# Statistics matmuls on tiles that VectorE has added in pairs

### What does this kernel compute?

```python
u = _causal_dwconv(u, conf_dw_w[l]) + conf_dw_b[l]        # width 31, 512 channels
u = silu(_layernorm(u, conf_ln_g[l], conf_ln_b[l]))       # mean and variance over 512 channels
y_a = u @ conf_w_out[l] + conf_b_out[l]
...
x = x + gt1[:, None, :] * ((ga * y_a + gb * y_b) @ w_o[l])
h2 = _modulate(_rmsnorm(x, norm2_g[l]), sh2, sc2)         # mean of squares over 1024 channels
gu = h2 @ w_gu[l]
...
x = x + gt2[:, None, :] * ffn
return _rmsnorm(x, final_g)
```

### What was edited?

In the convolution, VectorE adds neighbouring float32 tiles into one bf16 tile in place of the casts, and adds the neighbouring bf16 squares; two tiles each go to the statistics matmuls in place of four. In the second norm, VectorE adds the squares of tiles m-1 and m (m odd), behind the next unit's update of x, and four sums per column block go to the statistics matmuls in place of eight. With the filler, the remaining statistics matmuls come after its second unit, not after its first. The final norm stays as it was.

```diff
         def norm_pipe(pieces, order, unit, mode, filler=None, pops=1, lag=2):
             t = NT_N
-            left = [KD] * len(pieces)
-            reds, tasks = [], []
+            pair = mode != "final"
+            NS = KD // 2 if pair else KD
+            left = [NS] * len(pieces)
+            reds, adds, tasks = [], [], []
...
-                first, last = left[pi] == KD, left[pi] == 1
+                first, last = left[pi] == NS, left[pi] == 1
...
+            def add_pairs():
+                while adds:
+                    m, pi = adds.pop(0)
+                    s, n = (pi % 2) * 8 + m, pieces[pi][2]
+                    TT(t.sq[s][:, 0:n], t.sq[s - 1][:, 0:n], t.sq[s][:, 0:n], ALU.add, [t.B_sq[s - 1], t.B_sq[s]], [t.B_sq[s]])
+                    reds.append((m, pi))
+
             for (m, pi) in order:
                 unit(m, pieces[pi])
-                if len(reds) >= (lag if pieces[pi][2] == TU else lag + 1):
+                if len(reds) >= (1 if pair else lag if pieces[pi][2] == TU else lag + 1):
                     red(*reds.pop(0))
+                add_pairs()
                 sq(m, pi)
-                reds.append((m, pi))
+                if pair:
+                    if m % 2 == 1:
+                        adds.append((m, pi))
+                else:
+                    reds.append((m, pi))
                 pop(pops)
...
                 def after():
                     state["u"] += 1
-                    if state["u"] == 1:
+                    add_pairs()
+                    if state["u"] == 2:
                         while reds:
                             red(*reds.pop(0))
...
                     ACT(csq[:, j * TU:(j + 1) * TU], bank[b], AF.Square, [B_bank[b], B_vec], [B_csq[j]], bias=vcol(C_DWB + j))
-                    sch.op("dve", lambda e, j=j: e.tensor_copy(out=cbf[:, j * TU:(j + 1) * TU], in_=c32[:, j * TU:(j + 1) * TU]),
-                           reads=[B_c32[j]], writes=[B_cbf[j]])
+                    if j % 2 == 1:
+                        TT(cbf[:, j * TU:(j + 1) * TU], c32[:, (j - 1) * TU:j * TU], c32[:, j * TU:(j + 1) * TU], ALU.add,
+                           [B_c32[j - 1], B_c32[j]], [B_cbf[j]])
+                        TT(csq[:, j * TU:(j + 1) * TU], csq[:, (j - 1) * TU:j * TU], csq[:, j * TU:(j + 1) * TU], ALU.add,
+                           [B_csq[j - 1], B_csq[j]], [B_csq[j]])
...
-                        MM(bb, [(ones_c, src[:, j * TU:(j + 1) * TU]) for j in range(4)], list(B_src) + [B_cst])
+                        MM(bb, [(ones_c, src[:, j * TU:(j + 1) * TU]) for j in (1, 3)], [B_src[1], B_src[3], B_cst])
```

### Where does the old version spend its time?

How to read it: one execution, slowest core, us unless ns; L and a number is a source line. 1 busy time by engine, 2 the same in 40 slices (tenths; PEclk the granted TensorE clock), 3 DMA queues, 4 the chain that set the end, 5 groups by cost and what they waited for, 6 DMA issues and landing times.

```text
span 941.4 us, 13253 instructions; the slowest of 8 cores (936.0 to 941.4 us)
## 1 busy us (share of the span) xinstructions
PE 892.4 (95%) x4476; PEld 404.3 (43%) x4476; DVE 465.7 (49%) x697; ACT 315.5 (34%) x485; POOL 44.8 (5%) x71
## 2 busy tenths in 40 slices
PE   3589999999999999999999999999999999999994
PEld 0133444444444444444444444444444444444453
DVE  3845645676656566646542221462224522235587
ACT  3554766555522222237741111101110011110264
POOL 0000000000000000000110000000000000000022
PEclk9689999999999999999999999999999999999997
DMA  8984389250647725284007112240122211110046
GB/s 258 285 212 124 84 152 176 58 102 23 179 117 252 214 91 157 68 197 117 0 1 135 34 34 46 45 78 5 31 45 45 45 34 34 34 34 1 1 155 204
DMA packets 29156, 91.94 MB, mean 98 GB/s; under 512 B 3233, under 2 KB 13729, under 8 KB 24866
## 3 DMA queue, kind: packets, MB, share of 16 engines
q1 hardware_dynamic: 23474, 59.13, 20.3%
q0 software_dynamic: 5184, 31.57, 19.0%
q10 hardware_dynamic: 432, 0.39, 0.1%
HBM read 105.73 MB, written 8.39 MB: 121 GB/s over the span
## 4 chain that ended last, share of the span: by engine, by line
PE 88%; DMA 5%; DVE 2%; ACT 2%; issue 1%; SPq 1%; DVEq 0%; ACTq 0%
PE ps L349 67%; PE ps L957 16%; DMA arena<-wada 5%; PE ps L647 3%; ACT arena L328 1%; PE ps L510 1%; DVE arena L335 1%; DVE arena L331 1%; ACT L328 1%; SPq L418 1%; PE ps L584 0%; PE ps L442 0%; SPq L364 0%; DVEq L139 0%; DVE arena L459 0%
## 5 line engine op out<-in xcount | busy, mean ns | idle before, releaser
L349 PE MATMUL ps<-arena 128*128 128x512 bf16 (+1 forms) x3044 | 671.3, 382 | 7.0 <-ACT arena L328 4.2
L349 PEld LDWEIGHTS ps<-arena 128*128 128x128 bf16 (+1 forms) x3044 | 299.2, 98 | 371.5 <-issue 17.2
L331 DVE TENSOR_TENSOR arena<-ps,arena 128x512 bf16<-128x512 f32 (+1 forms) x156 | 107.7, 691 | 309.5 <-PE ps L349 226.4
L335 DVE SCALAR_TENSOR_TENSOR arena<-ps,arena 128x512 f32<-128x512 f32 (+2 forms) x216 | 156.4, 729 | 94.9 <-PE ps L957 42.8
L328 ACT ACTIVATE arena<-arena 128x512 bf16<-128x512 f32 (+4 forms) x224 | 138.0, 649 | 166.5 <-DVE arena L335 92.1
L328 ACT ACTIVATE arena<-ps 128x512 f32<-128x512 f32 x110 | 65.2, 594 | 301.8 <-PE ps L349 301.4
L957 PE MATMUL ps<-arena 128*128 128x512 bf16 (+1 forms) x752 | 159.1, 368 | 0.0
L328 ACT ACTIVATE arena<-ps,arena 128x512 f32<-128x512 f32 (+1 forms) x125 | 81.9, 687 | 129.3 <-PE ps L349 118.2
L957 PEld LDWEIGHTS ps<-arena 128*128 128x128 bf16 x752 | 74.0, 99 | 79.5
L331 DVE TENSOR_TENSOR arena<-arena 128x512 f32<-128x512 f32 (+3 forms) x138 | 90.8, 678 | 29.1 <-ACT arena L328 15.9
L338 DVE SCALAR_TENSOR_TENSOR arena<-arena 128x1024 f32<-128x1024 f32 x48 | 58.0, 1220 | 9.6 <-DMA arena<-wada 8.7
(11 more groups left out here) (19 smaller groups left out, 46.5 us busy)
## 6 DMA issues: line engine op xcount, KB each, us to landing
arena<-wada SPq DMA_DIRECT2D x48, 512.0 KB, 6.5
arena<-w POOLq DMA_DIRECT2D x21, 1024.0 KB, 9.7
arena<-arena SPq DMA_DIRECT2D x64, 130.0 KB, 2.8
arena<-xc SPq DMA_DIRECT2D x8, 1024.0 KB, 9.9
arena<-xc SPq DMA_DIRECT2D x4, 2048.0 KB, 16.2
arena<-wd POOLq DMA_DIRECT2D x8, 768.0 KB, 6.8
outT<-arena SPq DMA_DIRECT2D x24, 256.0 KB, 2.6
arena<-w POOLq DMA_DIRECT2D x6, 512.0 KB, 9.9
```

The lines of the kernel that those rows point to most:

```text
L331: sch.op(eng, lambda e: e.tensor_tensor(out=out, in0=in0, in1=in1, op=op), reads=reads, writes=writes)
L335: sch.op("dve", lambda e: e.scalar_tensor_tensor(out=out, in0=in0, scalar=scalar, in1=in1, op0=op0, op1=op1), reads=reads, writes=writes)
L349: fns.append(lambda e, lt=lt, rh=rh, i=i: e.matmul(bank[b], lhsT=lt, rhs=rh, start=(i == 0), stop=(i == n - 1)))
```

### How fast was the old version?

| | |
|---|---|
| time, median of 3 runs | 940.73 us (940.08 to 943.42) |
| the profiled execution | 942.92 us, span 941.4 us |
| cores | 936.0 to 941.4 us |
| TensorE busy | 892.4 us, 95%, 4476 matmuls |
| VectorE busy | 465.7 us, 49%, 697 instructions |
| ScalarE busy | 315.5 us, 34%, 485 instructions |
| the chain that ended last | TensorE 88%, DMA 5%, VectorE 2%, ScalarE 2% |

### What happened to the run time?

New time over old: 0.9956, so close to no change.

The kernel takes 937.37 us (median; 936.03 to 938.26) against 941.09 us for the kernel before, measured beside it. The ratio is 0.9956 (95% interval 0.9945 to 0.9966): about 4.1 us off, with 3.2 to 5.2 inside the interval, where 6.4 were forecast. On the scale of the first measurement that is 940.73 x 0.9956 = 936.6 us, inside the range that was given (the 937.37 us themselves lie just above it); the gain, 0.44%, stayed under the half per cent that was thought likely.

The account below looks back on a forecast made before the run. The prediction took TensorE as the bound in the convolution and second norm: 32 matmuls at 0.216 us, 6.9 us off, made 933.8 us; half a microsecond allowed for waits, forecast 934.3 us, 8 times in 10 between 932.5 and 937.0.

Parts of the forecast that it names:

- the range that was given: Whole kernel: predicted to take between 932.5 and 937.0 us, 8 times in 10.
- the half per cent that was thought likely: Whole kernel: faster by over 0.5%, chance 0.85; within 0.5%, 0.13; slower, 0.02.
- 32 matmuls at 0.216 us: Statistics matmuls: sixteen fewer in the convolution, sixteen in the second norm, TensorE time saved in full, 6.9 us off.
- The allowance for waits: Statistics matmuls waiting on late additions, above all where ScalarE is held by logarithm and table loads: half a microsecond in all.
- 3.54 of 3.67 us used for two units: Second norm: VectorE's two units with an addition cost at most 3.54 us against TensorE's 3.67 us, fitting barely.
- The way to the other side: Second norm: VectorE falls behind, sixteen statistics matmuls each wait 0.68 us, 10.9 us; kernel about 945 us; no separate chance.
- the additions were ready when the statistics matmuls came: Convolution: statistics come two matmul groups (3.5 us) later, leaving room for the square and two additions.

### Why was the prediction right in its direction and too high in the gain?

**What bounds the kernel.** The prediction took TensorE as the bound because it was busy for all of each slice, and counted 32 matmuls at 0.216 us, 6.9 us. For 28 of them, 6.0 us, that held: the convolution's first three rounds lost 2.6 us, what 12 matmuls cost, and the sixteen of the second norm were worth 16 x 0.216 = 3.45 us: with their one wait out of the way the stretch from the last convolution matmul to the first of the down projection took 386.0 us against 389.4 before.

**Where a full TensorE was not the bound.** The four matmuls of the convolution's last round gave nothing. Behind that round come units of the second mixer's short convolution, in which VectorE and ScalarE pass each product to and fro. The last product frees the bank that the next stage, the gates, waits for; it starts 28.74 us after the first matmul behind the convolution in the kernel before, in the change with eight tiny VectorE writes put in front of everything, and in the change with the last round's matmuls put back, whatever TensorE saves. TensorE ran on through its free banks, looked full, and then had to wait. In the kernel before, it would have wanted that bank 136 matmuls after 212.24 us, at 241.57, and the product ended at 240.98 + 0.69 = 241.67 us; the weights for the matmul into that bank were loaded at 241.78 us:

```profile
241.78 2.29 PEld L349 LDWEIGHTS ps<-arena 128*128 128x128 bf16 x12 [0.51 <-issue]
```

So TensorE was already 0.2 us ahead of the chain, and a busy share of 100% could not show that nothing was left to win. With and without the four matmuls (0.86 us), both times without the 0.4 us stop told below, the stretch up to the down projection took the same 387.2 us.

**The allowance for waits was the term that was mis-sized.** The prediction allowed half a microsecond in all for waits; by the time marks 6.9 - 4.5 = 2.4 us were lost, 0.9 of them in the four matmuls just told. The second norm's one late addition alone cost 1.4 us: when the first column block's logarithm and exponential are made, VectorE stands still for 2.24 us in front of the multiplication that needs them, and the next update of x and the addition come behind it. The prediction had named ScalarE's logarithm and table load as the place, but not that VectorE's program order puts a waiting instruction ahead of the addition. With every statistics matmul of the second norm issued two units later this wait went, and the stretch took 386.0 us against 387.6.

**Whether VectorE is too full.** It is not. The prediction bounded an addition by 0.68 us and found 3.54 of 3.67 us used for two units; a bf16 addition took 0.42 us, so it is 2 x 1.43 + 0.42 = 3.28 us. The way to the other side, each of sixteen matmuls waiting a whole addition, did not come: one waited. In the convolution the additions were ready when the statistics matmuls came, as forecast; with additions or with casts, VectorE's chain behind them took 28.74 us.

**A stop that no one put there.** With the change VectorE started an instruction of that same chain some 0.4 us late (29.10 in place of 28.74 us), and TensorE's idle time at the gates was 1.3 us. With eight tiny writes at the start, which move all of VectorE's later instructions by eight places, it was 0.9 us and the stretch took 387.2 us in place of 387.6.

**The sum.** From the last convolution matmul to the down projection: sixteen matmuls 3.45 us off, the late addition 1.4 us on and 0.2 us on for one matmul late in the same norm, for a reason that no row shows, the stop 0.4 us on, the last round's four nothing. One thing was gained that the forecast had not counted: in the kernel before, the norm's first statistics matmul came 0.4 us late, behind ScalarE's square, and with pairs it comes later in the program and waits for nothing. With 2.6 us from the first three rounds that is 2.6 + 3.45 - 1.4 - 0.2 - 0.4 + 0.4 = 4.45 us off; the marks show 2.6 + 1.9 = 4.5 us, the ratio 0.9956 (0.9945 to 0.9966) 4.1 us. The main cause of the outcome is thus the one forecast, matmuls taken from TensorE where it is the bound: 6.0 us for 28 of 32 of them, less two delays in VectorE. That the time still fell inside the range is owed to the width of the range; these losses were not foreseen in it.

### What carries over to other kernels?

A busy engine with a queue of free buffers can be full and still be ahead of a slower chain: before counting a saving there, look up when the next buffer comes free and when the engine would want it. When a new step is put between two engines that were matched by a fixed distance, look for the instructions in its queue that wait for a third engine, and give the consumer more distance; here issuing the matmul two units later took the whole 1.4 us wait away. Time marks inside the trace, here the same in all cores within 0.25 us, separate effects of 0.4 us that the time of the whole kernel cannot.

### What was not expected of the hardware?

VectorE stops for about 0.4 us at every 128th of its instructions, as the trace records them from 0, waits counted. In the trace of the change these are among others the numbers 443, 571 and 699, which show as idle time of 0.47, 0.36 and 0.46 us with no other engine to blame, in the same places on all eight cores. In all seven kernels traced, behind the first hundred records, every VectorE instruction that starts over 0.3 us after all that it waits for has one of the numbers 315, 443, 571, 699, 827, 1083, 1211, 1339 and 1467, which are 128 or 256 apart, or comes one or two behind it. In the kernel before, the same numbers show a gap as well, but 443 falls where VectorE is still working at the instruction before, and nothing is lost. Number 827 does cost something there: it is the second norm's first update of x, which starts 0.27 us after the matmul that it waits for and holds up the square and the first statistics matmul. With eight instructions put in front, the numbers stay and the instructions under them change. What the engine does there no run shows. The Trainium skill (Runtime: NRT & Kernel Launch, Instruction fetch mechanics) says that an engine's instructions are refilled in blocks of 256 and that crossing a block is mostly hidden; the spacing here is half of that, and in a chain of dependent instructions the stop was not hidden.
